# Inverse roots of token norms made by ScalarE alone, and a reordered tile feed, in a two-block network on one NeuronCore

## The chip, the cores and the metric

The kernel runs on one core of one Trainium2 chip. TensorE (PE) multiplies into eight PSUM banks of 128 x 512 floats, VectorE (DVE) and ScalarE (ACT) read those banks and on-chip memory, and GpSimd (POOL) and SyncE (SP) mostly issue transfers. The metric is device time in microseconds, from one launch; lower is better.

## The reference, cut to what matters

The network has a first block of four layers (attention, gated convolution, a second kind of attention, attention again) and a second block of two layers (a gMLP and long-convolution mixer, then attention, each followed by a SwiGLU). Nearly every layer begins with a norm over the 1024 channels of each token:

```python
def rmsnorm(x, g):
    xf = x.astype(jnp.float32)
    y = xf * lax.rsqrt(jnp.mean(xf * xf, axis=-1, keepdims=True) + EPS)
    return (y * g.astype(jnp.float32)).astype(x.dtype)

def modulate(x, g, shift, scale):
    return rmsnorm(x, g) * (1 + scale) + shift
```

There are 512 tokens (`LATENT`), and in the second block 256 context tokens beside them (`BOTH`). The normed tokens are then multiplied by a weight matrix.

## The kernel before, in words

Tokens lie along the free dimension and channels along the 128 partitions, so the 1024 channels are eight tiles (`KT`) of 128 x 512 (for `BOTH` sixteen, 128 x 512 and 128 x 256 by turns). A product is made in three passes of a rounded format: an operand is split into a high part and the low remainder, and PE adds high x high, high x low, low x high (lines 410 to 412). Weights come in slots of 1 MB, two slots by turns: ACT makes a slot's high part (`take_high`, line 384) and DVE its low part (`take_low`, line 390). `SplitPairs.load` on SP fetches a slot's next chunk only when that slot's low part is done.

The stages are programs with one instruction list for each engine, written out by hand, with semaphores between them; each engine runs its list in order. Between stages all engines meet, and the rows name that wait PEq. A split norm (`SplitNorm`) goes like this. The squares of the tokens are summed over the channels by a PE product with a constant matrix, into bank 7 (512 tokens) and bank 6 (256 tokens). In the layers called `summed` here this sum has already been made at the end of the stage before, by `TailSquares`, whose squares run on ACT between its slot work. Then the inverse root is made: DVE reads the bank and adds epsilon (line 668, `take_means`), ACT takes the square root (line 632, `take_roots`), DVE takes the reciprocal (line 675, `invert`). Before a function of another set ACT loads a table (`ACT_TABLE_LOAD`).

After that the `Feed` makes the tiles. DVE builds tile y, normed and scaled, into a ring of four places (line 599); ACT copies it to its high part (line 312); DVE makes the low part (line 334, or 332 where the shift is added in the same step). PE waits for the low part of channel tile kt before its products with kt, in the first pass over a slot; the second pass over the same slot finds all tiles ready. In what follows, m0, m1, ... are the builds, L0, L1, ... the low parts. The order on DVE in the feed is m0 m1 m2 L0 m3 L1 m4 L2 and so on. Slot 0's halves are usually made at the end of the stage before (`halve_ahead`); slot 1's high part is on ACT directly behind the roots, and slot 1's low part on DVE directly behind the reciprocal where the norm makes its own squares, or behind the tiles where it is `summed`.

Eleven places are touched by the change. Split norms that make their own squares: the first layer (A0), the first SwiGLU (`feed_forward`, `BOTH`) and the second attention's projection (`project_q`, `BOTH`). `Summed` split norms: layers B, C, A1 and the second SwiGLU. A layer norm in `output_b`, the end of the B layer, with its own code. `filter_spectra`, the stage ahead of the gMLP, which makes the statistics for it (`Statistics`) between its own work. The gMLP itself, whose norm is given these statistics and only feeds tiles. And `final_norm` with class `Norm`. The feed is also used by the three layer outputs with transposed heads (`SplitTurn`).

Of the kernel before, what the change touches and what calls it, by code (L numbers as in the profile page):

```python
# [11 lines left out]
ALU = mybir.AluOpType  # L12
# [24 lines left out]
def layout(entries):  # L37
    at, out = 0, {}
    for name, width in entries:
# [12 lines left out]
)  # L52
CON, CON_COLS = layout([("ones", P), ("mean", P), ("ident", P), ("rot64", P), ("rot128", P), ("one_row", 31 + P),
                        ("four_rows", 12 + P), ("two_rows", 4 + P), ("inv_n", 1), ("length", 2)])
# [56 lines left out]
class Core:  # L111


    def __init__(self, nc, ctx):
# [7 lines left out]
        self.rstd = self.sb("rstd", TOK)  # L122
        self.ps = [ctx.enter_context(nc.psum_tensor(f"bank{b}", [P, BANK], F32)) for b in range(8)]
# [169 lines left out]
class Feed:  # L293
# [21 lines left out]
    def vector(self, k, dve):  # L315
# [10 lines left out]
        for y in range(3):  # L326
            build(y)
        for y, place in enumerate(self.places):
# [6 lines left out]
            ins.then_inc(low.sem, 1)  # L335
            build(y + 3)
# [185 lines left out]
class Norm:  # L522
# [5 lines left out]
    def scalar(self, k, act, u):  # L528
        squares, root, shifted, normed = (k.named(n) for n in ("squares", "root_ready", "shifted", "normed"))
# [5 lines left out]
        for r, (c, n) in enumerate(self.ranges):  # L535
            act.wait_ge(k.drained[7 - r], u.full(7 - r))
            act.activation(k.root[:, c:c + n], k.rstd[:, c:c + n], ACT.Sqrt).then_inc(root.sem, 1)  # L537
# [20 lines left out]
    def vector(self, k, dve, u):  # L558
        root, inverse, normed = (k.named(n) for n in ("root_ready", "rstd_ready", "normed"))
        for r, (c, n) in enumerate(self.ranges):  # L560
            dve.wait_ge(k.filled[7 - r], u.full(7 - r))
            dve.tensor_scalar(k.rstd[:, c:c + n], k.ps[7 - r][:, 0:n], EPS, None, ALU.add)\  # L562
               .then_inc(k.drained[7 - r], 1)
        for r, (c, n) in enumerate(self.ranges):
            dve.wait_ge(root.sem, root.at(r + 1))
            dve.reciprocal(k.rstd[:, c:c + n], k.root[:, c:c + n]).then_inc(inverse.sem, 1)  # L566
# [12 lines left out]
    def counts(self):  # L579
        n = KT * len(self.ranges)  # L580
        return dict(squares=n, root_ready=len(self.ranges), rstd_ready=len(self.ranges), normed=n,
                    **({"shifted": n} if self.shift else {}))


class SplitNorm:
# [33 lines left out]
    def square(self, k, act):  # L619
        squares, added = k.named("squares"), k.named("square_added")  # L620
# [7 lines left out]
    def take_roots(self, k, act, u):  # L628
        root = k.named("root_ready")
        for r, (c, n) in enumerate(self.ranges):  # L630
            act.wait_ge(k.drained[7 - r], self.full(u, r))
            act.activation(k.root[:, c:c + n], k.rstd[:, c:c + n], ACT.Sqrt).then_inc(root.sem, 1)
# [18 lines left out]
    def vector(self, k, dve, u):  # L651
        self.k, self.dve = k, dve
        if not self.given:
            self.take_means(k, dve, u)
        halve_first(k, dve, u, "take_low", self.phase, 0)
        if not self.given:
            self.invert(k, dve)
        if not (self.summed or self.given):
            halve_first(k, dve, u, "take_low", self.phase, 1)
        self.feed.vector(k, dve)  # L660
        if self.summed or self.given:
            halve_first(k, dve, u, "take_low", self.phase, 1)
        u.add(self.banks())

    def take_means(self, k, dve, u):
        for r, (c, n) in enumerate(self.ranges):
            dve.wait_ge(k.filled[7 - r], self.full(u, r))
            dve.tensor_scalar(k.rstd[:, c:c + n], k.ps[7 - r][:, 0:n], EPS, None, ALU.add)\
               .then_inc(k.drained[7 - r], 1)

    def invert(self, k, dve):
        root, inverse = k.named("root_ready"), k.named("rstd_ready")
        for r, (c, n) in enumerate(self.ranges):
            dve.wait_ge(root.sem, root.at(r + 1))
            dve.reciprocal(k.rstd[:, c:c + n], k.root[:, c:c + n]).then_inc(inverse.sem, 1)
# [7 lines left out]
    def counts(self):  # L683
        n, r = len(self.order), len(self.ranges)
        return dict(**self.feed.counts(), **({} if self.given else dict(root_ready=r, rstd_ready=r)),
# [3 lines left out]
class Statistics(SplitNorm):  # L689
# [37 lines left out]
    def counts(self):  # L727
        n, r = len(self.order), len(self.ranges)
        return dict(root_ready=r, rstd_ready=r, squares=n, square_added=n - r)
# [9 lines left out]
class TailSquares:  # L739
# [10 lines left out]
    def scalar(self, act):  # L750
        k, p = self.k, self.phase

        def square(u, i, s):
            for t in range(2):
                b, f = p.bank(s, t), 4 * i + 2 * s + t
                act.wait_ge(k.drained[b], u.full(b, i))
# [1132 lines left out]
def output_b(k, w, G, CV, out, follow, lit):  # L1889

    res = Residual(out)
    centred, squares, added, root, inverse, scaled, active = (k.named(n) for n in (
        "centred", "squares", "square_added", "root_ready", "rstd_ready", "normed", "activated"))
    tile = [slice(kt * LAT, (kt + 1) * LAT) for kt in range(KT)]
    u = [k.uses.copy() for _ in range(4)]
    with ExitStack() as ctx:
# [43 lines left out]
        def _(act):  # L1940
# [5 lines left out]
            halve_first(k, act, u[2], "take_high", out, 0)  # L1946
            act.wait_ge(k.drained[6], u[2].full(6))
            act.activation(k.root[:, 0:LAT], k.rstd[:, 0:LAT], ACT.Sqrt).then_inc(root.sem, 1)
# [11 lines left out]
        def _(dve):  # L1960
# [5 lines left out]
            dve.wait_ge(k.filled[6], u[3].full(6))  # L1966
            dve.tensor_scalar(k.rstd[:, 0:LAT], k.ps[6][:, :], EPS, None, ALU.add).then_inc(k.drained[6], 1)
            halve_first(k, dve, u[3], "take_low", out, 0)
            dve.wait_ge(root.sem, root.at(1))
            dve.reciprocal(k.rstd[:, 0:LAT], k.root[:, 0:LAT]).then_inc(inverse.sem, 1)  # L1970
# [2038 lines left out]
```

## Time and profile before

| what | value |
|---|---|
| median of 3 runs | 3489.56 us (3489.02 to 3490.71) |
| the profiled execution | 3496.51 us, its span 3494.7 us |
| PE busy, share of the span | 3192.0 us, 91% |
| DVE busy | 1876.4 us, 54% |
| ACT busy | 1124.4 us, 32% |
| mean granted TensorE clock | 0.961 |

The span runs from the first to the last instruction. The profiled execution is 7 us above the median of the timed runs. PE is the engine with the least idle time; what the other engines do costs time where PE waits for it.

### The profile page before, as it was taken

The numbers are of one execution on the slowest core, as the hardware profiler recorded it, in microseconds if no ns is written. First come the engines' busy times: TensorE is split into PE (matmuls) and PEld (weight loads), VectorE is DVE, ScalarE is ACT, GpSimd is POOL, SyncE is SP. The second block draws the span as 40 slices with busy tenths as digits, with TensorE's granted clock in tenths as the row PEclk, the third lists the DMA queues.
The fourth block names the chain that finished last, engine by engine and source line by source line (L and its number), as shares of the span: only waits on it lengthen the run. The fifth ranks groups of instructions, "written<-read, shape, count | busy, mean of one in ns | idle before, by whom it ended". The sixth has DMA issues, their size and how long they took to land. (4 is left out here: it accounts for less than half of the span.)

```text
span 3494.7 us, 39262 instructions
## 1 busy us (share of the span) xinstructions
PE 3192.0 (91%) x15464; PEld 2504.9 (72%) x15464; DVE 1876.4 (54%) x2778; ACT 1124.4 (32%) x2065; POOL 133.2 (4%) x154
## 2 busy tenths in 40 slices
PE   6998897998899888898999888899999789989997
PEld 4876664666678653497888557688888667767875
DVE  4647698544663866614243898445253555442333
ACT  3346323355332822322122222321212144532221
POOL 0000000100100000001000120000000100000000
PEclk9999999999999999899999999999999899999999
DMA  4223212211321421221111215124142411122221
GB/s 147 85 61 134 78 59 85 85 48 38 138 96 59 127 103 72 85 76 46 61 60 42 89 61 181 73 90 139 60 151 84 150 57 30 65 74 95 96 90 55
DMA packets 57151, 299.18 MB, mean 86 GB/s; under 512 B 8375, under 2 KB 8631, under 8 KB 31080
## 3 DMA queue, kind: packets, MB, share of 16 engines
q1 hardware_dynamic: 46744, 259.90, 21.0%
q0 software_dynamic: 10256, 37.23, 3.3%
q8 instruction: 99, 1.62, 0.2%
q14 instruction: 52, 0.43, 0.0%
HBM read 269.05 MB, written 15.73 MB: 81 GB/s over the span
## 5 line engine op out<-in xcount | busy, mean ns | idle before, releaser
L410 PE MATMUL bank<-high,slot_high 128*128 128x512 f32 (+1 forms) x3344 | 1240.5, 371 | 137.2 <-DVE low L334 78.3
L411 PE MATMUL bank<-low,slot_high 128*128 128x512 f32 (+1 forms) x3344 | 1228.2, 367 | 0.0
L412 PE MATMUL bank<-high,slot_low 128*128 128x512 f32 (+1 forms) x3344 | 1225.2, 366 | 0.0
L390 DVE TENSOR_TENSOR slot_low<-slot,slot_high 128x2048 fp32r<-128x2048 f32 (+1 forms) x172 | 390.3, 2270 | 979.3 <-ACT slot_high L384 979.2
L410 PEld LDWEIGHTS bank<-high,slot_high 128*128 128x128 f32 x3344 | 636.2, 190 | 273.5 <-issue 120.7
L384 ACT ACTIVATE slot_high<-slot 128x2048 fp32r<-128x2048 f32 (+1 forms) x172 | 325.4, 1893 | 1364.4 <-PE bank L412 1171.2
L411 PEld LDWEIGHTS bank<-low,slot_high 128*128 128x128 f32 x3344 | 638.3, 191 | 109.8 <-issue 4.5
L412 PEld LDWEIGHTS bank<-high,slot_low 128*128 128x128 f32 x3344 | 635.8, 190 | 108.8
L1093 DVE TENSOR_REDUCE least<-bank 128x1 f32<-128x128 f32 (+2 forms) x224 | 105.2, 504 | 131.8 <-PE bank L3408 51.8
L1144 ACT ACTIVATE prob<-bank,least 128x128 f32<-128x128 f32 (+2 forms) x224 | 121.2, 555 | 36.9 <-DVE least L1097 29.9
L449 PE MATMUL bank<-slot_high,low 128*128 128x256 f32 x448 | 125.7, 280 | 0.0
L448 PE MATMUL bank<-slot_low,high 128*128 128x256 f32 x448 | 125.7, 280 | 0.0
L447 PE MATMUL bank<-slot_high,high 128*128 128x256 f32 x448 | 125.6, 280 | 0.0
L1531 DVE SCALAR_TENSOR_TENSOR X<-bank,mod,X 128x512 f32<-128x512 f32 x112 | 67.3, 648 | 62.2 <-PE bank L412 62.1
L837 DVE CUSTOM_DVE_ANT_0 whole<-whole,cond_wide,vec 128x1024 f32<-128x1024 f32 x56 | 71.3, 1281 | 35.7 <-DMA whole<-in_mod 35.7
L3180 PE MATMUL bank<-h_turned,h_table 128*128 128x512 f32 x160 | 76.1, 631 | 14.3 <-DVE h_folded L3261 4.7
L1227 PE MATMUL bank<-k_now,q_now 128*128 128x128 f32 (+3 forms) x256 | 80.9, 443 | 6.4 <-DMA k_now<-a_qk 4.2
L447 PEld LDWEIGHTS bank<-slot_high,high 128*128 128x128 f32 x448 | 85.4, 191 | 0.3
L448 PEld LDWEIGHTS bank<-slot_low,high 128*128 128x128 f32 x448 | 84.9, 190 | 0.3
L449 PEld LDWEIGHTS bank<-slot_high,low 128*128 128x128 f32 x448 | 84.9, 190 | 0.0
L3199 PE MATMUL bank<-h_table,h_packed 128*128 128x256 f32 (+1 forms) x384 | 72.5, 350 | 9.1 <-DVE h_packed L3289 9.1
L3199 PEld LDWEIGHTS bank<-h_table,h_packed 128*128 128x128 f32 x384 | 64.7, 195 | 19.7 <-DVE h_packed L3289 10.9
(382 smaller groups left out, 3809.2 us busy)
## 6 DMA issues: line engine op xcount, KB each, us to landing
slot<-in_gu SPq DMA_DIRECT2D x44, 1024.0 KB, 4.7
slot<-in_a_in SPq DMA_DIRECT2D x32, 1024.0 KB, 4.8
whole<-in_mod POOLq DMA_DIRECT2D x56, 512.0 KB, 3.6
slot<-in_e_rest SPq DMA_DIRECT2D x16, 1024.0 KB, 4.8
slot<-in_down SPq DMA_DIRECT2D x16, 1024.0 KB, 4.8
spectra<-f_spectrum SPq DMA_DIRECT2D x12, 1024.0 KB, 3.8
h_spectrum<-spectra SPq DMA_DIRECT2D x12, 1024.0 KB, 5.0
mod_raw<-in_mod SPq DMA_DIRECT2D x22, 512.0 KB, 5.5
```

What stands on the lines that cost most here:

```text
L384: act.activation(k.slot_high[s][:, 0:n], k.slot[s][:, 0:n], ACT.Copy).then_inc(k.high[s], 1)
L390: dve.tensor_tensor(k.slot_low[s][:, 0:n], k.slot[s][:, 0:n], k.slot_high[s][:, 0:n].bitcast(F32), ALU.subtract).then_inc(k.low[s], 1)
L410: pe.matmul(out, wh, xh, start=kt == 0, stop=False)
L411: pe.matmul(out, wh, xl, start=False, stop=False)
L412: mm = pe.matmul(out, wl, xh, start=False, stop=kt == self.kt - 1)
L447: pe.matmul(out, xh, wh, start=kt == 0, stop=False)
L448: pe.matmul(out, xh, wl, start=False, stop=False)
L449: mm = pe.matmul(out, xl, wh, start=False, stop=kt == self.kt - 1)
L1093: ins = dve.tensor_reduce(self.least[:, 2 * x + y:2 * x + y + 1], bank, AX.X, ALU.min)
L1144: act.activation(self.prob[x % 2][m][:, c:c + n], bank, ACT.Exp, bias=self.least[:, one:one + 1], scale=-1.0, accum_out=self.total[:, 2 * ...
L1227: return pe.matmul(bank[:, 0:n], q_now[hh][m][:, q * P:(q + 1) * P], k_now[hh][m][:, c:c + n], start=True, stop=stop)
L3199: mm = pe.matmul(k.ps[q % 2][:, parity * m:(parity + 1) * m], tiles[:, src:src + P], table[n][:, at:at + m], start=(f, kind) == (0, 0), st ...
```

## The change

The inverse root is made by ACT alone, from the bank: Ln of the scaled mean plus scaled epsilon, then Exp of minus a half of it, with a constant that takes the scale back out. The addition and the reciprocal on DVE are gone. A one-column Ln (`warm_log`) is put ahead of the squares so that its table is loaded there. Slot 1's low part follows the tiles everywhere, and the feed builds two tiles ahead of L0 rather than three; the third is built behind L0. In the filter stage PE waits for banks 6 and 7 to be read before its first transform (they were read by an engine ahead of it before).

```diff
+    def warm_log(self, act):
+
+        act.activation(self.warm[:, self.warmed:self.warmed + 1], self.c("eps", 1), ACT.Ln)
+        self.warmed += 1
...
-        for y in range(3):
+        for y in range(2):
             build(y)
...
             ins.then_inc(low.sem, 1)
+            if y == 0:
+                build(2)
             build(y + 3)
...
     def square(self, k, act):
+        k.warm_log(act)
...
     def take_roots(self, k, act, u):
...
+            act.wait_ge(k.filled[7 - r], self.full(u, r))
+            act.activation(k.root[:, c:c + n], k.ps[7 - r][:, 0:n], ACT.Ln, bias=k.c("eps", 1),
+                           scale=LOG_SCALE).then_inc(k.drained[7 - r], 1)
+        for r, (c, n) in enumerate(self.ranges):
             act.wait_ge(k.drained[7 - r], self.full(u, r))
-            act.activation(k.root[:, c:c + n], k.rstd[:, c:c + n], ACT.Sqrt).then_inc(root.sem, 1)
+            act.activation(k.rstd[:, c:c + n], k.root[:, c:c + n], ACT.Exp, bias=k.c("unscale", 1),
+                           scale=-0.5).then_inc(inverse.sem, 1)
...
     def vector(self, k, dve, u):
         self.k, self.dve = k, dve
-        if not self.given:
-            self.take_means(k, dve, u)
         halve_first(k, dve, u, "take_low", self.phase, 0)
         if not self.given:
-            self.invert(k, dve)
-        if not (self.summed or self.given):
-            halve_first(k, dve, u, "take_low", self.phase, 1)
+            self.await_inverse(k, dve)
         self.feed.vector(k, dve)
-        if self.summed or self.given:
-            halve_first(k, dve, u, "take_low", self.phase, 1)
+        halve_first(k, dve, u, "take_low", self.phase, 1)
         u.add(self.banks())
...
+                if f == 0:
+                    k.warm_log(act)
                 act.wait_ge(k.drained[b], u.full(b, i))
...
+                if x == 0:
+                    for b in (7, 6):
+                        pe.wait_ge(k.drained[b], u[0].full(b))
...
-            stats.take_means(k, dve, u[1])
             dve.wait_ge(tables_in.sem, tables_in.at(80))
...
-                    stats.invert(k, dve)
+                    stats.await_inverse(k, dve)
```

The last four pieces are `TailSquares.square` and three places of `filter_spectra`. `Norm` and the layer norm of `output_b` get the same Ln and Exp in place of the same add, root and reciprocal; `Norm` gets a `warm_log`, `output_b` and `Statistics` none.

How the lists of instructions change, at three places. On ACT, from the meeting of the engines at the head of layer C (line 2085, now 2087) to the first tiles; `root` and `rstd` are the statistics, `slot_high` the slot's high part. Before:

```order
L2085 UNCONDITIONAL_BRANCH [waits barrier_Pool_Activation_PE_DVE_SP_release]
L632 ACT_TABLE_LOAD
L632 ACTIVATE root<-rstd 128x512 [waits drained7]
L384 ACTIVATE slot_high_10<-slot_5 128x2048 [waits landed1,filled3]
L312 ACTIVATE high<-whole 128x512 [waits tile_made] x8
```

The same stretch now:

```order
L2087 UNCONDITIONAL_BRANCH [waits barrier_Pool_Activation_PE_DVE_SP_release]
L641 ACTIVATE root<-bank,con 128x512 [waits filled7]
L645 ACT_TABLE_LOAD
L645 ACTIVATE rstd<-root,con 128x512 [waits drained7]
L393 ACTIVATE slot_high_11<-slot_5 128x2048 [waits landed1,filled3]
L319 ACTIVATE high<-whole 128x512 [waits tile_made] x8
```

The table load, which stood ahead of the wait, now stands between the two functions, and the slot's high part still stands ahead of the first tile's.

On DVE, the head of the first SwiGLU, where the tiles are 512 and 256 wide by turns; `mod_gain` is the scale of the tiles, `mod` the shift. Before:

```order
L668 TENSOR_SCALAR rstd<-bank 128x512 [waits filled7]
L668 TENSOR_SCALAR rstd<-bank 128x256 [waits filled6]
L675 RECIPROCAL rstd<-root 128x512 [waits root_ready]
L675 RECIPROCAL rstd<-root 128x256 [waits root_ready]
L390 TENSOR_TENSOR slot_low_221<-slot_5,slot_high_219 128x2048 [waits slot_high1,rstd_ready]
L599 SCALAR_TENSOR_TENSOR whole<-X,mod_gain,rstd 128x512
L599 SCALAR_TENSOR_TENSOR whole<-X,mod_gain,rstd 128x256
L599 SCALAR_TENSOR_TENSOR whole<-X,mod_gain,rstd 128x512
L332 SCALAR_TENSOR_TENSOR low<-whole,mod,high 128x512 [waits tile_high]
```

The same stretch now, with the end of the tiles behind the line of dots:

```order
L607 SCALAR_TENSOR_TENSOR whole<-X,mod_gain,rstd 128x512 [waits rstd_ready]
L607 SCALAR_TENSOR_TENSOR whole<-X,mod_gain,rstd 128x256
L339 SCALAR_TENSOR_TENSOR low<-whole,mod,high 128x512 [waits tile_high]
L607 SCALAR_TENSOR_TENSOR whole<-X,mod_gain,rstd 128x512
L607 SCALAR_TENSOR_TENSOR whole<-X,mod_gain,rstd 128x256
...
L339 SCALAR_TENSOR_TENSOR low<-whole,mod,high 128x512 [waits tile_high]
L339 SCALAR_TENSOR_TENSOR low<-whole,mod,high 128x256 [waits tile_high]
L399 TENSOR_TENSOR slot_low_222<-slot_5,slot_high_220 128x2048 [waits slot_high1]
```

Five instructions have gone from the head of the list, one of them (slot 1's low part) to the end of the tiles, and one build has gone behind L0.

On ACT, the end of the whole program, in `final_norm`; `H` holds the squares. Before:

```order
L534 ACTIVATE H<-X 128x512 x8
L537 ACT_TABLE_LOAD
L537 ACTIVATE root<-rstd 128x512 [waits drained7]
```

And now:

```order
L153 ACT_TABLE_LOAD
L153 ACTIVATE warm<-con 128x1
L544 ACTIVATE H<-X 128x512 x8
L547 ACTIVATE root<-bank,con 128x512 [waits filled7]
L550 ACT_TABLE_LOAD
L550 ACTIVATE rstd<-root,con 128x512 [waits drained7]
```

One table load now stands ahead of the squares, and one between Ln and Exp.

## Rows read from the trace of the kernel before

**Rows 1.** What PE waited for: total us, times, longest.

```profile
PE bank L410 <- DVE low L334: 78.3, 24, 15.0
```

**Rows 2.** Head of layer C in order of time: start us, us, instruction, idle before it.

```profile
652.91 1.28 ACT L632 ACT_TABLE_LOAD   x1 [1.47 <-PEq L1896]
...
654.74 1.89 ACT L384 ACTIVATE slot_high<-slot 128x2048 fp32r<-128x2048 f32 x1
654.87 3.35 DVE L675 RECIPROCAL rstd<-root 128x512 f32<-128x512 f32 x1 [1.22 <-ACT root L632]
...
660.25 0.68 DVE L334 TENSOR_TENSOR low<-whole,high 128x512 fp32r<-128x512 f32 x1
660.85 0.74 DVE L599 SCALAR_TENSOR_TENSOR whole<-X,vec,rstd 128x512 f32<-128x512 f32 x1
...
661.08 0.77 PE L410 MATMUL bank<-high,slot_high 128*128 128x512 f32 x1 [8.45 <-DVE low L334]
```

**Rows 3.** Groups of instructions on ACT by shape: count, busy us, mean ns.

```profile
L312 ACT ACTIVATE high<-whole 128x512 fp32r<-128x512 f32 x72 | 45.1, 629 | 45.0 <-DVE whole L599 25.4 <-DVE whole L1617 5.2 <-DVE whole L1935 4.9
L1952 ACT ACTIVATE b_conv<-b_conv,vec 128x512 f32<-128x512 f32 x8 | 5.4, 722 | 1.1 <-DVE b_conv L1973 1.1
L1289 ACT ACTIVATE b_gate<-bank,vec 128x512 f32<-128x512 f32 x8 | 5.3, 683 | 28.7 <-PE bank L412 28.6
```

**Rows 4.** Head of layer A0 in order of time.

```profile
25.78 0.69 DVE L668 TENSOR_SCALAR rstd<-bank 128x512 f32<-128x512 f32 x1 [8.73 <-PE bank L643]
...
31.97 2.29 DVE L390 TENSOR_TENSOR slot_low<-slot,slot_high 128x2048 fp32r<-128x2048 f32 x1
...
36.16 0.68 DVE L334 TENSOR_TENSOR low<-whole,high 128x512 fp32r<-128x512 f32 x1
```

**Rows 5.** Head of layer A1 in order of time.

```profile
931.07 1.28 ACT L632 ACT_TABLE_LOAD   x1 [1.47 <-PEq L1686]
...
940.49 0.69 DVE L334 TENSOR_TENSOR low<-whole,high 128x512 fp32r<-128x512 f32 x1
```

**Rows 6.** Head of the first SwiGLU in order of time.

```profile
2186.22 1.76 ACT L625 ACTIVATE whole<-X 128x512 f32<-128x512 f32 x4 [15.97 <-PEq L2732]
...
2198.86 1.02 DVE L668 TENSOR_SCALAR rstd<-bank 128x512 f32<-128x512 f32 x2 [12.93 <-PE bank L643]
...
2209.17 0.75 DVE L332 SCALAR_TENSOR_TENSOR low<-whole,mod,high 128x512 fp32r<-128x512 f32 x1
```

**Rows 7.** Layer norm in `output_b` in order of time.

```profile
587.29 0.69 DVE L1967 TENSOR_SCALAR rstd<-bank 128x512 f32<-128x512 f32 x1 [3.77 <-PE bank L1917]
...
592.85 5.36 ACT L1952 ACTIVATE b_conv<-b_conv,vec 128x512 f32<-128x512 f32 x8 [1.10 <-DVE b_conv L1973]
...
601.38 0.68 DVE L334 TENSOR_TENSOR low<-whole,high 128x512 fp32r<-128x512 f32 x1
```

**Rows 8.** Filter stage in order of time, at the reciprocal and one round later.

```profile
1332.46 4.96 DVE L675 RECIPROCAL rstd<-root 128x512 f32<-128x512 f32 x2
1333.06 1.88 PE L2910 MATMUL bank<-f_w,f_hidden 128*128 128x512 f32 x4
...
1338.19 7.37 PE L2910 MATMUL bank<-f_w,f_hidden 128*128 128x512 f32 x12 [3.26 <-DVE f_forward L2995]
...
1365.17 7.75 PE L2910 MATMUL bank<-f_w,f_hidden 128*128 128x512 f32 x16
```

**Rows 9.** Final norm in order of time.

```profile
3480.20 0.69 DVE L562 TENSOR_SCALAR rstd<-bank 128x512 f32<-128x512 f32 x1 [9.92 <-PE bank L553]
...
3484.97 5.39 DVE L570 SCALAR_TENSOR_TENSOR H<-X,vec,rstd 128x512 f32<-128x512 f32 x8
```

**Rows 10.** Stretches: length, busy us (instructions), granted PE clock, DMA share, GB/s.

```profile
661.08:665.00 3.92, 3.92 (x9) 2.85 (x10) 3.92 (x7) 1.89 (x3) 0.00 (x0) 0.50 0.00 0
2187.00:2192.00 5.00, 5.00 (x10) 2.71 (x11) 0.00 (x0) 2.96 (x7) 0.22 (x1) 0.66 0.90 338
2796.00:2801.00 5.00, 4.95 (x15) 2.91 (x16) 0.00 (x0) 3.84 (x9) 0.76 (x2) 1.00 0.84 313
```

More of the change, by code:

```diff
@@ L528, in scalar @@
     def scalar(self, k, act, u):
-        squares, root, shifted, normed = (k.named(n) for n in ("squares", "root_ready", "shifted", "normed"))
+        squares, inverse, shifted, normed = (k.named(n) for n in ("squares", "rstd_ready", "shifted", "normed"))
+        k.warm_log(act)
         n_r = len(self.ranges)
@@ L558, in vector @@
     def vector(self, k, dve, u):
-        root, inverse, normed = (k.named(n) for n in ("root_ready", "rstd_ready", "normed"))
+        inverse, normed = (k.named(n) for n in ("rstd_ready", "normed"))
         for r, (c, n) in enumerate(self.ranges):
[L561 to L566, printed above, removed]
             dve.wait_ge(inverse.sem, inverse.at(r + 1))
@@ L628, in take_roots @@
     def take_roots(self, k, act, u):
-        root = k.named("root_ready")
+        inverse = k.named("rstd_ready")
+        for r, (c, n) in enumerate(self.ranges):
+            act.wait_ge(k.filled[7 - r], self.full(u, r))
+            act.activation(k.root[:, c:c + n], k.ps[7 - r][:, 0:n], ACT.Ln, bias=k.c("eps", 1),
+                           scale=LOG_SCALE).then_inc(k.drained[7 - r], 1)
         for r, (c, n) in enumerate(self.ranges):
             act.wait_ge(k.drained[7 - r], self.full(u, r))
-            act.activation(k.root[:, c:c + n], k.rstd[:, c:c + n], ACT.Sqrt).then_inc(root.sem, 1)
+            act.activation(k.rstd[:, c:c + n], k.root[:, c:c + n], ACT.Exp, bias=k.c("unscale", 1),
+                           scale=-0.5).then_inc(inverse.sem, 1)
     def tensor(self, k, pe, u):
@@ L652, in vector, with await_inverse @@
         self.k, self.dve = k, dve
-        if not self.given:
-            self.take_means(k, dve, u)
         halve_first(k, dve, u, "take_low", self.phase, 0)
         if not self.given:
-            self.invert(k, dve)
-        if not (self.summed or self.given):
-            halve_first(k, dve, u, "take_low", self.phase, 1)
+            self.await_inverse(k, dve)
         self.feed.vector(k, dve)
-        if self.summed or self.given:
-            halve_first(k, dve, u, "take_low", self.phase, 1)
+        halve_first(k, dve, u, "take_low", self.phase, 1)
         u.add(self.banks())
[L665 to L675, printed above, removed]
+    def await_inverse(self, k, dve):
+        inverse = k.named("rstd_ready")
         dve.wait_ge(inverse.sem, inverse.at(len(self.ranges)))
@@ L1891, in output_b @@
     res = Residual(out)
-    centred, squares, added, root, inverse, scaled, active = (k.named(n) for n in (
-        "centred", "squares", "square_added", "root_ready", "rstd_ready", "normed", "activated"))
+    centred, squares, added, inverse, scaled, active = (k.named(n) for n in (
+        "centred", "squares", "square_added", "rstd_ready", "normed", "activated"))
     tile = [slice(kt * LAT, (kt + 1) * LAT) for kt in range(KT)]
@@ L1946, in _ @@
             halve_first(k, act, u[2], "take_high", out, 0)
+            act.wait_ge(k.filled[6], u[2].full(6))
+            act.activation(k.root[:, 0:LAT], k.ps[6][:, :], ACT.Ln, bias=k.c("eps", 1),
+                           scale=LOG_SCALE).then_inc(k.drained[6], 1)
             act.wait_ge(k.drained[6], u[2].full(6))
-            act.activation(k.root[:, 0:LAT], k.rstd[:, 0:LAT], ACT.Sqrt).then_inc(root.sem, 1)
+            act.activation(k.rstd[:, 0:LAT], k.root[:, 0:LAT], ACT.Exp, bias=k.c("unscale", 1),
+                           scale=-0.5).then_inc(inverse.sem, 1)
             halve_first(k, act, u[2], "take_high", out, 1)
@@ L1980, in _ @@
             u[3].add([7])
-    k.end(u, **tail.counts(), **mod.counts(), centred=KT, squares=KT, square_added=KT - 1, root_ready=1, rstd_ready=1, normed=KT, activated=KT,
+    k.end(u, **tail.counts(), **mod.counts(), centred=KT, squares=KT, square_added=KT - 1, rstd_ready=1, normed=KT, activated=KT,
           **feed.counts())
```

18 lines of the change are left out of this document (10 added, 8 removed).

## The prediction

> **What bounds the kernel now.** I read the list of waits first. PE is busy for nine tenths of the span, so only its idle time can be won. The largest entry of it is the wait of the first pass over a slot for the tiles' low parts [rows 1]: 78.3 us in 24 waits, one of them 15 us long. The timeline of one stage head, layer C, shows how such a wait comes about [rows 2]. All engines are released at 652.91, the sum of squares already lies in its bank, and PE stands idle for 8.45 us until 661.08. In between lie a table load of 1.28, a root, the reciprocal of 3.35, three builds and L0. ACT makes slot 1's high part (1.89) beside the reciprocal, so there it costs nothing. Then PE follows DVE: it waits tile by tile, because a build and a low part together (0.74 and 0.68, a little overlapped) take as long as PE's three products or longer. Only from about the sixth tile on, when the builds are used up and the low parts follow one another, does PE run freely. Two things follow. What counts is the start of L0, less what the change puts behind L0 on DVE. And a gain here lasts, since PE's own products come next.
>
> **The new chain.** It starts at T, where the bank is full and ACT is free. None of its functions are in the trace, so I take the nearest rows [rows 3]. Ln reads a bank with a column as bias, as the gate's function does: 0.68. Exp reads on-chip memory with a column as bias: 0.72. The list of instructions puts a table load between them: 1.28 [rows 2]. Slot 1's high part then stands on ACT ahead of the first tile's high part, and nothing covers it any longer: 1.89 [rows 2] and 0.63 [rows 3]. L0 begins at T + 0.68 + 1.28 + 0.72 + 1.89 + 0.63 = T + 5.20. DVE has m0 and m1 ready by then (Exp ends at T + 2.68, and two builds take 1.5). Bounds: with the plain 0.63 for both functions the chain is 0.14 shorter; with 0.2 more on each, 0.4 longer.
>
> **B, C and the second SwiGLU.** In C, L0 moves from 660.25 to 652.91 + 5.20 = 658.11 [rows 2], 2.14 earlier. From it comes off m2, which now stands behind L0: 0.74. That leaves 1.40. The other two heads repeat the pattern, with the same 7.34 us from release to L0: 3 x 1.40 = 4.2.
>
> **A1.** Here the add on DVE waited for a transfer of the lambda vectors; ACT no longer depends on that. L0 stood 940.49 - 931.07 = 9.42 behind the release [rows 5]: 9.42 - 5.20 - 0.74 = 3.5.
>
> **A0.** The add began at 25.78, L0 at 36.16 [rows 4]. The one-column Ln delays the squares; its table load takes the place of another in front of them. It has no row; I take 0.2, between nothing and 0.63. Slot 1's low part, 2.29 between reciprocal and tiles, leaves this stretch. L0 now: 25.78 + 0.2 + 5.20 = 31.18, 4.98 earlier, less m2: 4.2.
>
> **First SwiGLU and projection of Q.** The squares are the first thing that ACT does there [rows 6], and now a table load and the one-column Ln stand ahead of them: 1.28 + 0.2 = 1.5 on the path. Ln and Exp run twice, the second time over 256 columns, which I estimate at two thirds (0.45 and 0.48). From the old add's start to L0: 1.5 + 5.20 + 0.45 + 0.48 = 7.63, against 2209.17 - 2198.86 = 10.31 [rows 6]. That is 2.68, less 0.74: 1.94, and as much in the projection, whose rows have the same distance: 3.9. One thing comes off. PE's rest before the squares becomes 1.5 longer, and the clock may fall. After equal rests, 5 us of squares ran at a mean granted clock of 0.66 in the first SwiGLU and 1.00 in the projection [rows 10]. A fall in the projection costs 5 x 0.34 = 1.7; I take it as happening, and zero as the other bound.
>
> **Slot 1's low part, moved at these three heads.** Behind it on DVE stand only the next slot's work and evacuations that come later. PE needs it after its second pass over slot 0, which starts with the last tile: 24 products at about 0.22 (half of the 3.92 / 9 = 0.44 that they take at a granted clock of 0.50 [rows 10]), 5.2 us, against 2.29. So it is covered; uncovered it would cost 2.29 at each. SP's fetch of slot 1's second chunk goes out later by the tiles' ten or so us. PE comes to that chunk after the two slots of 48 products, 21 us, and the queue has nothing in between that is due earlier.
>
> **Layer norm in `output_b`.** The add began at 587.29 [rows 7]. ACT has Ln, load and Exp done at 587.29 + 2.68 = 589.97, the slot's high part at 591.86, the table of the gate function at 593.14. Its eight functions (5.36) started at 592.85 before [rows 7], so they now end at 598.5 and not at 598.2. The first high part ends at 599.13, and L0 starts there instead of at 601.38: 2.25, less m2 0.74: 1.5. So here ACT, not DVE, sets the pace.
>
> **Filter stage.** The reciprocals of the two statistics, 4.96 us, stood on DVE ahead of the evacuation that PE waited for: four products, 3.26 idle, twelve more in 7.37 [rows 8]. One round later the same sixteen run through in 7.75. Without the reciprocals the end moves from 1338.19 + 7.37 = 1345.56 to 1333.06 + 7.75 = 1340.81: 4.75. The lower bound is the idle time alone, 3.26. The Ln and Exp here lie in time in which ACT has nothing to do; PE's new wait for the banks is for an Ln that ends some 20 us ahead.
>
> **Final norm.** Table load and one-column Ln ahead of the squares: 1.5 later. Then 2.68 in place of add, root and reciprocal, which took 3484.97 - 3480.20 = 4.77 [rows 9]: 4.77 - 2.68 - 1.5 = 0.6.
>
> **The rest.** The four other feeds (the gMLP and three outputs) get the order m0 m1 L0. DVE waits for the first high part where m1 is shorter than it: 0.3 in the gMLP, whose m1 has 256 columns, nothing in the others; bound 0.74 at each. The one-column Ln of the four `TailSquares` lies on ACT between two slots' high parts, where PE works for 10 us on a slot; hidden. Uncovered, they would cost 1.5 each.
>
> **Sum.** 4.2 + 3.5 + 4.2 + 3.9 - 1.7 + 1.5 + 4.75 + 0.6 - 0.3 = 20.7 us. Against the profiled execution (span 3494.7, 3496.51 with what lies around it) that is 3475.8. The runs' median is 7 us below that execution; I take the difference from it: 3489.56 - 20.7 = 3468.9. The forecast is 3469, faster by 0.6%. About 0.2%, 7 us, is what a measurement of this kernel can tell from no change. Its own range, from the bounds (functions 0.14 shorter or 0.4 longer at nine places, the filter stage 1.5 less, the clock 1.7 either way at three squares, feeds up to 2.7 worse): 3462 to 3477.
>
> **Rivals.**
>
> *A table switch costs more than its load.* Exp needs Ln's result, and a function behind a load may have to wait as long again. Against it: in C the load ends at 654.19 and the slot's high part, with a root ahead of it, starts at 654.74 [rows 2], which leaves no room. If it were so, 1.28 at nine chains and three loads ahead of squares, 15.4, would be lost: a gain of 5, 3484, no difference that can be told. The Trainium skill, in ScalarE: Activation LUTs, section What ACT_TABLE_LOAD costs, gives 1283 ns for the load and about 1380 ns of drain behind it for every switch. By its figure the loss would be 16.6, an estimate; the load's 1.28 agrees with the trace, the drain shows in no row of it. Chance 0.04.
>
> *Ln and Exp need only one load.* Then 1.28 at nine chains, 11.5, comes on top: 3457. Against it stands the list of instructions, which has a load between them everywhere. The Trainium skill, in the same page under Table sets: the hidden batching unit, says that one set holds both. Chance 0.02.
>
> *The clock stays low: slower than before.* After 8.45 us of rest PE starts at a granted clock of 0.50, that is 1.2 of 2.4 GHz, and it is still there 3.9 us later [rows 10]. Today that costs nothing, since the tiles set the pace. With m2 and m3 between L0 and L1 PE gets a new hole of about 0.7 us behind the first three products. If the clock then stayed down through the second pass, 24 products would take 0.44 instead of 0.22: 5.3 at each of eight heads, 42 us, and the sum would turn to +21: 3511. It decides against the change from about half of that on, some twelve products at the low level at every head. For it speaks that the trace of before has no such hole at this place; against it, that some 7 us pass between the first products and the sixth tile, nearly twice the 3.9 for which the clock has been shown low. Chance 0.03.
>
> *Part of the gain is taken back.* Slot 1's low part or its fetch comes late after all (3 x 2.29), the fall of the clock comes at more heads, or a later transfer does not move along: a gain of 7 to 13, around 3479. Chance 0.11.
>
> **How the numbers follow.** Forecast 0.80, the rivals 0.04, 0.02, 0.03 and 0.11. The forecast's range and some of the last rival make 8 in 10: 3460 to 3477. Faster by over 0.2%: 0.80 + 0.02 + 0.11, less a little for the edge, 0.92. Within 0.2%: 0.05. Slower: 0.03.
>
> **What would show it.** Ln, load and Exp end 2.7 us behind each release, and L0 starts 5.2 behind it in B, C and A1. PE's waits for L0 in B and C are 6.3 instead of 8.45. The sixteen products of the filter stage run without a hole. The projection's squares show a clock under 1. It is wrong if Exp starts later than 2 us after Ln, if the first tile's high part does not stand behind slot 1's, or if PE waits at the second slot of a head.

## The result, and the profile after

| | before | changed | ratio, 95% interval |
|---|---|---|---|
| median of 14 runs each, us | 3488.78 (3483.32 to 3491.66) | 3479.14 (3474.23 to 3484.06) | 0.9977 (0.9970 to 0.9984) |
| the profiled execution, us | 3496.51 | 3478.48 | |
| its span, us, and granted clock | 3494.7, 0.961 | 3476.7, 0.966 | |

The kernel became faster by 0.23%, 9.6 us between the medians. The forecast was 20.7 us and 3469, with a range from 3460 to 3477: both missed. The two profiles differ by 18.0 us; against its 14 runs the profile of before lies above the longest, so the pair flatters the change.

The chain itself came out as described. The head of layer C, in order of time on ACT, DVE and PE [rows 2]:

```profile
645.80 0.69 ACT L641 ACTIVATE root<-bank,con 128x512 f32<-128x512 f32 x1 [1.49 <-PEq L1898]
646.50 1.28 ACT L645 ACT_TABLE_LOAD   x1
647.80 0.72 ACT L645 ACTIVATE rstd<-root,con 128x512 f32<-128x512 f32 x1
648.43 1.89 ACT L393 ACTIVATE slot_high<-slot 128x2048 fp32r<-128x2048 f32 x1
648.55 1.42 DVE L607 SCALAR_TENSOR_TENSOR whole<-X,vec,rstd 128x512 f32<-128x512 f32 x2 [4.91 <-ACT rstd L645]
650.23 1.13 ACT L319 ACTIVATE high<-whole 128x512 fp32r<-128x512 f32 x2
650.87 0.69 DVE L341 TENSOR_TENSOR low<-whole,high 128x512 fp32r<-128x512 f32 x1 [0.90 <-ACT high L319]
...
651.71 0.77 PE L419 MATMUL bank<-high,slot_high 128*128 128x512 f32 x1 [6.21 <-DVE low L341]
```

Ln, the load and Exp take 2.72 from 645.80; L0 starts 5.07 behind T (forecast 5.20), and PE stands for 6.21 instead of 8.45. A1 has the same 5.07, and PE's wait for the low parts as a whole fell from 78.3 [rows 1, 5] to 62.8:

```profile
922.26 0.69 ACT L641 ACTIVATE root<-bank,con 128x512 f32<-128x512 f32 x1 [1.49 <-PEq L1688]
...
927.33 0.69 DVE L341 TENSOR_TENSOR low<-whole,high 128x512 fp32r<-128x512 f32 x1 [0.31 <-ACT high L319]
```

```profile
PE bank L419 <- DVE low L341: 62.8, 30, 12.5
```

The filter stage has lost its hole: sixteen products in one piece where 1.88, a hole of 3.26 and 7.37 stood [rows 8].

```profile
1322.69 7.75 PE L2912 MATMUL bank<-f_w,f_hidden 128*128 128x512 f32 x16
```

The layer norm in `output_b` goes from its Ln to L0 in 594.00 - 582.35 = 11.65, where the add stood 14.09 ahead of it [rows 7], and the final norm from its Ln to the first scaled tile in 2.75 instead of 4.77 [rows 9]:

```profile
582.35 0.69 ACT L1950 ACTIVATE root<-bank,con 128x512 f32<-128x512 f32 x1 [1.44 <-PE bank L1919]
...
594.00 0.69 DVE L341 TENSOR_TENSOR low<-whole,high 128x512 fp32r<-128x512 f32 x1
...
3463.96 0.69 ACT L547 ACTIVATE root<-bank,con 128x512 f32<-128x512 f32 x1 [5.31 <-PE bank L567]
...
3466.71 5.39 DVE L578 SCALAR_TENSOR_TENSOR H<-X,vec,rstd 128x512 f32<-128x512 f32 x8 [14.00 <-ACT rstd L550]
```

So these places gained about what was forecast, and yet half of the gain is missing in the times. To find where, the starts of the same ACT and DVE instructions in both traces were subtracted (the lead of the changed kernel, median over stretches of 25 us). It steps up at each head. But it also sinks slowly in three stretches in which no instruction was touched: by 2.4 in the first products of A0 (50 to 200), by 3.1 in those of A1 (925 to 1125), and by 4.0 in the first SwiGLU, from 21.4 at 2250 to 17.4 at 2675. In the last of them PE is busy without a break at a granted clock of 1.00 in both, and still gets through fewer products. The stretch of 400 us, first in the profile of before, then in that of the changed kernel (length, busy us with the count of products for PE, weight loads, DVE, ACT, POOL, granted clock, DMA share, GB/s):

```profile
2240.00:2640.00 400.00, 400.00 (x2287) 349.11 (x2286) 174.35 (x240) 78.22 (x92) 19.00 (x36) 1.00 0.32 111
```

```profile
2240.00:2640.00 400.00, 400.00 (x2266) 347.36 (x2265) 173.67 (x236) 77.52 (x90) 18.99 (x36) 1.00 0.32 108
```

21 products of 175 ns are 3.7 us. One thing differs for these products: the address of their tiles. The change allocates `warm`, 16 columns, ahead of all later tiles. In the addresses that the two builds give, 231 tiles lie 64 bytes further on (the high tiles of the first SwiGLU at 71744 instead of 71680), and the other 41 keep their place, the slots among them. The two new constants move nothing: they fit into the space up to the next tile.

### The profile page after: what moved, and what is told of

Read it like the earlier page. It is cut to its first block and busy times, and to the rows that moved or that the text cites. A ratio compares the mean times of both kernels' runs of the same rounds, so it can differ in the third digit from the quotient of the medians.

```text
span 3476.7 us, 39263 instructions
## 1 busy us (share of the span) xinstructions
PE 3197.4 (92%) x15464; PEld 2503.5 (72%) x15464; DVE 1834.9 (53%) x2752; ACT 1143.0 (33%) x2094; POOL 131.7 (4%) x154
## 5 line engine op out<-in xcount | busy, mean ns | idle before, releaser
L419 PE MATMUL bank<-high,slot_high 128*128 128x512 f32 (+1 forms) x3344 | 1243.1, 372 | 118.8 <-DVE low L341 62.8
```

The lines of the kernel that those rows point to most:

```text
L419: pe.matmul(out, wh, xh, start=kt == 0, stop=False)
```

## The experiments

Each ratio is to runs of the kernel before that were taken with it on the same chip; "unshifted" means the layout of before, "shifted" that of the changed kernel. The median of before was 3487.62 beside the runs e1 to e4, 3488.35 beside g1 to g4 and 3490.56 beside h1 to h4. So where two medians of different groups are subtracted, the difference is uncertain by up to 3 us, and the ratios say more.

**e1: the kernel before again.** No edit.

> The kernel before, unchanged, profiled a second time. The changed kernel was 18.0 us shorter than before between the two profiles (3496.51 to 3478.48), but only 9.6 between the medians (3488.78 to 3479.14). Theory A, the first profile of before was a long execution: this one lies near 3488, its granted clock nearer 0.966 than 0.961, and against it the stage heads show a smaller gain than the 18 us. Theory B, products run slower in the changed kernel: the products of the first SwiGLU (2250 to 2740) take 172.4 ns again, as in the first profile of before, against 174 in the changed kernel; by A alone this number varies between runs of one kernel.

3490.14 in one run, span 3488.4, clock 0.963. Part of A holds: the first profile was 6.3 longer than this one, in steps of 1 to 2 us (at 1520, 1640, 2200 and 2920). B holds too: the products of the first SwiGLU have the pace of the first profile again.

```profile
2240.00:2640.00 400.00, 400.00 (x2288) 349.09 (x2287) 176.24 (x240) 78.45 (x92) 18.98 (x36) 1.00 0.32 109
```

**e2: the kernel before with the layout of the changed one.**

```diff
-                        ("four_rows", 12 + P), ("two_rows", 4 + P), ("inv_n", 1), ("length", 2)])
+                        ("four_rows", 12 + P), ("two_rows", 4 + P), ("inv_n", 1), ("eps", 1), ("unscale", 1), ("length", 2)])
...
         self.rstd = self.sb("rstd", TOK)
+        self.warm, self.warmed = self.sb("warm", 16), 0
```

> The kernel before, with nothing but the 16 extra columns and the two extra constants allocated and not used, so that every tile behind them lies 64 bytes further on, as in the changed kernel. If the place of the tiles costs TensorE time (theory B, layout): products of 174 ns in the first SwiGLU, and 3 to 6 us slower than before. If not (theory A, chance between executions): same time within 2 us, and 172 ns or whatever the second profile of before shows.

3502.33 (3499.26 to 3504.38) against 3487.62: ratio 1.0038 (1.0026 to 1.0051), 14.7 us slower, more than expected. No instruction was added. The pace is that of the changed kernel:

```profile
2240.00:2640.00 400.00, 400.00 (x2265) 347.36 (x2265) 173.31 (x238) 75.77 (x89) 19.00 (x36) 1.00 0.32 109
```

**e3: the changed kernel in the layout of before.**

```diff
-                        ("four_rows", 12 + P), ("two_rows", 4 + P), ("inv_n", 1), ("eps", 1), ("unscale", 1), ("length", 2)])
+                        ("four_rows", 12 + P), ("two_rows", 4 + P), ("inv_n", 1), ("eps", 1), ("unscale", 1), ("length", 2), ("warm", 4)])
...
-        self.warm, self.warmed = self.sb("warm", 16), 0
+        self.warmed = 0
...
-        act.activation(self.warm[:, self.warmed:self.warmed + 1], self.c("eps", 1), ACT.Ln)
+        act.activation(cols(self.con, CON["warm"] + self.warmed % 4, 1), self.c("eps", 1), ACT.Ln)
```

> The changed kernel with the one-column results written into the unused end of the constants, so that every tile lies where it did before. Theory B, layout: 3 to 6 us faster than the changed kernel, ratio to before about 0.9963, products of the first SwiGLU back at 172.4 ns. Theory A: ratio 0.9973 as for the changed kernel, about 3479.

3468.91 (3465.09 to 3476.85): ratio 0.9947 (0.9935 to 0.9960), 18.7 us faster than before and 10.2 faster than the changed kernel; its interval and that of the changed kernel do not meet. Its profile has the pace of before:

```profile
2240.00:2640.00 400.00, 400.00 (x2288) 349.09 (x2287) 176.24 (x240) 78.46 (x92) 19.00 (x36) 1.00 0.33 111
```

e2 and e3 settle theory B, layout: either way round, the place of the tiles is worth 10 to 15 us. They also give two pairs in which only the computation differs, and one in which only the layout does. The lead in us, at places of the earlier kernel's time:

| place | e1 to e3 (unshifted) | e2 to changed (shifted) | e3 to changed (the shift alone) |
|---|---|---|---|
| 50, behind the head of A0 | 3.9 | 4.2 | 0.8 |
| 200, end of A0's first products | 3.9 | 4.2 | -1.5 |
| 650, behind the head of C | 11.4 | 7.4 | -2.5 |
| 925, behind the head of A1 | 14.7 | 11.2 | -1.9 |
| 1125, end of A1's first products | 14.7 | 11.1 | -5.0 |
| 1325, ahead of the filter stage's gain | 16.2 | 12.0 | -5.5 |
| 1350, behind it | 21.1 | 16.7 | -5.5 |
| 2250, behind the head of the first SwiGLU | 22.6 | 21.1 | -6.3 |
| 2675, end of the first SwiGLU | 22.7 | 21.1 | -10.3 |
| 3100, behind the head of the second SwiGLU | 20.9 | 23.7 | -9.7 |

With equal layouts the lead is flat inside the three stretches; with the shift alone it sinks by 2.3, 3.1 and 4.0 in them, 9.4 of the 9.7. The rest are single steps of 1 to 2 us, of either sign.

The slope is not made of waits that come and go. From 2400 to 2500 the starts of the products repeat in rounds of twelve, and every round takes 2.100 us in e3 and 2.119 to 2.120 in the changed kernel, though in e3 the DMA share goes from 0.00 to 0.34 and DVE's busy time from 0 to 4.25 us between stretches of 10 us. A collision of TensorE with the traffic of other engines, a rival to the address itself, would come and go with that traffic; it is not seen.

**e4: slot 1's high part last.**

```diff
             self.take_roots(k, act, u)
-        halve_first(k, act, u, "take_high", self.phase, 1)
         self.feed.scalar(k, act)
+        halve_first(k, act, u, "take_high", self.phase, 1)
```

> The changed kernel with slot 1's high part made on ScalarE behind the high parts of the tiles instead of ahead of them (1.89 us) at every head that goes through the common normaliser. If L0 gates the heads as the prediction's chain has it: L0 at T + 3.2 instead of T + 5.1, and 1.9 us gained at each of 8 heads (A0, A1, B, C, two SwiGLUs, projection of Q, and as far as the high part was ahead there): 10 to 15 us faster than the changed kernel, ratio to before near 0.9935. Rival, the tiles' pace decides and not the first: PE falls behind DVE again from the second tile on, and only m2's 0.7 per head is left, 0 to 5 us. Second rival: slot 1's low part comes too late for PE's second slot and 2 to 3 us per head are lost again.

3475.66 (3472.60 to 3479.63): ratio 0.9963 (0.9950 to 0.9976), 3.5 below the changed kernel's median; the two intervals meet, so the times alone do not show this gain. L0 in C starts 4.20 behind T (647.20 to 651.40), not 3.2. The expectation left DVE out: m0 and m1 end 1.45 behind Exp, and L0 stands in line behind them. So of the 1.89 only 5.07 - 4.20 = 0.87 had been exposed, and the first rival's 0 to 5 us is what was seen.

```profile
647.20 0.69 ACT L641 ACTIVATE root<-bank,con 128x512 f32<-128x512 f32 x1 [1.49 <-PEq L1898]
...
649.95 1.41 DVE L607 SCALAR_TENSOR_TENSOR whole<-X,vec,rstd 128x512 f32<-128x512 f32 x2 [4.91 <-ACT rstd L645]
...
651.40 0.69 DVE L341 TENSOR_TENSOR low<-whole,high 128x512 fp32r<-128x512 f32 x1
```

**g1: a gap of 64 bytes in the first SwiGLU alone.** e3, and:

```diff
     with ExitStack() as ctx:
+        if layer == 0:
+            k.sb("ff_gap", 16, ctx)
         op = Operand(k, ctx, width)
```

> The changed kernel in the layout of before, with 16 unused columns (64 bytes) ahead of the operand tiles of the first SwiGLU alone; every other stage keeps its place. If the place of these tiles sets the pace of TensorE there: 228 products per 40 us from 2240 to 2680 instead of 230 to 231, 4 to 5 us lost in this stage, and the products of A0 and A1 as fast as without the shift (3469 + 4 = 3473 to 3474 in all). If the slow products come from elsewhere (the one-column results, the tables, the clock): 230 to 231 products, and about 3469.

3470.83 in one run. The loss of pace is confined to this stage: the lead against e3 is 1.6 at 1325, 1.7 at 2200 and -2.8 at 2675, so 4.5 go in this stage and nothing in A1. A round of twelve products takes 2.120 us.

```profile
2240.00:2640.00 400.00, 400.00 (x2265) 347.37 (x2264) 176.28 (x240) 77.49 (x92) 19.09 (x36) 1.00 0.33 111
```

**g2: the same gap with 512 bytes** (128 instead of 16 columns).

> As the one before, with 128 unused columns (512 bytes) ahead of the first SwiGLU's operand. If what counts is the address modulo some boundary (up to 512 bytes): 230 to 231 products per 40 us again, no loss. If any move is bad here (the distance to the slots, which stay where they are): 228, and 4 to 5 us lost.

3471.69 in one run, and the pace of the unshifted layout, so not any move is bad. The 2.8 above e3 are in steps elsewhere (2.1 at 1200, 1.3 at 1625, 1.0 at 1950), where nothing differs.

```profile
2240.00:2640.00 400.00, 400.00 (x2288) 349.10 (x2287) 176.25 (x240) 78.50 (x92) 19.08 (x36) 1.00 0.32 109
```

**g3: the changed kernel, all tiles 128 bytes on.**

```diff
-        self.warm, self.warmed = self.sb("warm", 16), 0
+        self.warm, self.warmed = self.sb("warm", 32), 0
```

> The changed kernel with 32 instead of 16 columns for the one-column results, so that all tiles behind them lie 128 instead of 64 bytes further on than before. If a boundary of 128 bytes counts: the pace and the time of the unshifted kernel, 3469, ratio to before 0.9947. If a coarser boundary or the distance counts: slow products at one or more of A0, A1 and the first SwiGLU, and 3472 to 3480.

3477.01 (3472.90 to 3487.16): ratio 0.9971 (0.9961 to 0.9982). The pace of the first SwiGLU is now better than before, but A0 loses 2.6 (lead against e3 at 50 and 225), A1 3.0, and the second SwiGLU, which 64 bytes had not touched, 1.2. A boundary of 128 bytes does not explain this; which place is good differs from stage to stage. A round of twelve products takes 2.093 to 2.094 us.

```profile
2240.00:2640.00 400.00, 400.00 (x2294) 350.90 (x2294) 175.11 (x238) 77.53 (x90) 18.99 (x36) 1.00 0.33 110
```

**g4: e3 and e4 together.** Both edits above.

> The changed kernel in the layout of before, and slot 1's high part on ScalarE behind the tiles' high parts. The two gains add if they are independent: 3468.9 less the 0.87 per head that the profile showed at four to six heads, 3464 to 3466, ratio to before about 0.9935. By the chain of the prediction alone (1.9 per head) it would be 3455 to 3459. If the time of the unshifted kernel was luck, it lies at 3472 or above.

3464.13 (3460.30 to 3469.24): ratio 0.9933 (0.9920 to 0.9947), 4.8 below e3, at the upper edge of what the 0.87 per head gives and far from the 1.9 per head. Its interval meets that of e3, but the lead against e3 steps up by 0.8 at the head of C, 1.5 at the first SwiGLU and 0.9 at the second. Against the changed kernel, 0.9977 (0.9970 to 0.9984), the two edits together are clear.

**h1: three tiles built ahead again.** e3, and:

```diff
-        for y in range(2):
+        for y in range(3):
             build(y)
...
-            if y == 0:
-                build(2)
             build(y + 3)
```

> The changed kernel in the layout of before, with three tiles built ahead of the first low part again instead of two. The prediction took m2 (0.74 per head) off each gain because it stands behind L0 now. If the order of m2 and L0 decided that, this kernel would start L0 later and lose nothing in the end. In the profile of the changed kernel DVE is idle for 0.90 between m1 and L0, so m2 fits in there: L0 at the same time, DVE done 0.74 earlier at each head, and 4 to 6 us faster than the unshifted kernel's 3468.9, 3463 to 3465. If the order makes no difference to the end: 3467 to 3470.

3464.11 (3459.93 to 3468.54): ratio 0.9931 (0.9918 to 0.9945), 4.8 below e3. The two intervals meet here too; the lead against e3 steps up by 0.6 at the head of C, 1.3 at the first SwiGLU and 0.6 at the second. m2 fits into the wait for the first high part: L0 starts 5.08 behind T, as in the changed kernel, with m2 done.

```profile
642.40 0.69 ACT L639 ACTIVATE root<-bank,con 128x512 f32<-128x512 f32 x1 [1.49 <-PEq L1896]
...
645.16 2.08 DVE L605 SCALAR_TENSOR_TENSOR whole<-X,vec,rstd 128x512 f32<-128x512 f32 x3 [4.91 <-ACT rstd L643]
...
647.48 0.69 DVE L341 TENSOR_TENSOR low<-whole,high 128x512 fp32r<-128x512 f32 x1 [0.24 <-ACT high L319]
```

e4 and h1 fit one account: from Exp on DVE has eight builds and eight low parts to do, and both edits shorten the time that it stands still in between (0.90 in the changed kernel, 0.24 in h1, none in e4).

**h2: slot 1's low part back ahead of the tiles.** e3, and:

```diff
+        if not (self.summed or self.given):
+            halve_first(k, dve, u, "take_low", self.phase, 1)
         self.feed.vector(k, dve)
-        halve_first(k, dve, u, "take_low", self.phase, 1)
+        if self.summed or self.given:
+            halve_first(k, dve, u, "take_low", self.phase, 1)
```

> The changed kernel in the layout of before, with slot 1's low part back ahead of the tiles at A0, the first SwiGLU and the projection of Q (the other heads had it behind already). The prediction has 2.29 per head for the move, covered by PE's second pass: L0 1.0 to 2.3 later at three heads, as far as DVE waits for the first high part anyway, 3 to 7 us slower than the unshifted kernel, 3472 to 3476. If the move had brought nothing (or slot 1's low part had become late behind the tiles): 3467 to 3470 or faster.

3477.01 (3475.06 to 3480.24): ratio 0.9967 (0.9956 to 0.9978), 8.1 above e3 between the medians and 7.0 by the ratios, whose intervals just meet. L0 of A0 starts 8.28 behind T instead of 5.07, 3.2 later: the low part begins only when slot 1's high part is done, so m0 and m1 are pushed behind both. In the lead against e3 that costs 1.9 at A0, 3.2 at the first SwiGLU and 1.8 at the projection of Q, 6.9 together; the rest is in single steps in stages that do not differ. The 1.8 is the least certain: over the projection's squares the clock was 0.67 here and 1.00 in e3.

```profile
25.12 0.69 ACT L641 ACTIVATE root<-bank,con 128x512 f32<-128x512 f32 x1 [1.01 <-PE bank L657]
...
29.75 2.29 DVE L399 TENSOR_TENSOR slot_low<-slot,slot_high 128x2048 fp32r<-128x2048 f32 x1 [3.31 <-ACT slot_high L393]
31.96 1.41 DVE L607 SCALAR_TENSOR_TENSOR whole<-X,vec,rstd 128x512 f32<-128x512 f32 x2
...
33.40 0.69 DVE L341 TENSOR_TENSOR low<-whole,high 128x512 fp32r<-128x512 f32 x1
```

**h3: 64 bytes between the high and the low tiles of the first SwiGLU.** e3, and (the new argument `gap` is 0 elsewhere):

```diff
         self.high = k.sb("high", tiles * stride, ctx, dt=F32R)
+        if gap:
+            k.sb("gap", gap, ctx)
         self.low = k.sb("low", tiles * stride, ctx, dt=F32R)
...
-        op = Operand(k, ctx, width)
+        op = Operand(k, ctx, width, gap=16 if layer == 0 else 0)
```

> The layout of before, with 64 bytes between the high and the low tiles of the first SwiGLU's operand, so that the high tiles keep their place and the low tiles and all behind them move. If the distance between what TensorE reads one after another counts, or the place of the low tiles or of the hidden layer: 228 products per 40 us. If only the place of the operand's high tiles counts: 230 to 231.

3471.49 in one run. Neither answer as put: the pace is mixed, 232 and 233 products per 40 us from 2240 on, 228 and 229 from 2320 to 2400 and from 2520 to 2600. A round of twelve products takes 2.093 to 2.094 us from 2400 to 2500 and 2.120 from 2340 to 2380.

**h4: 64 bytes ahead of the hidden layer's tiles.** e3, and:

```diff
+        if layer == 0:
+            k.sb("ff_gap", 16, ctx)
         hidden = Operand(k, ctx, width, tiles=most, ring=False)
```

> The layout of before, with 64 bytes between the operand of the first SwiGLU and the tiles of its hidden layer. If the hidden layer's tiles or the evacuation tiles behind them make the slow products: 228 per 40 us, throughout or in the down projections alone (two thirds of the loss in the gate and up products would then be missing). If the operand's tiles do: 230 to 231.

3470.61 in one run. Slow products in the same two stretches (2.120 us a round), in between the pace of e3 (2.100). Those stretches are the down projections, which stream the hidden layer's tiles; the gate and up projections stream the operand's, which kept their place. First e3, then h4, in both stretches:

```profile
2335.00:2375.00 40.00, 40.00 (x231) 34.88 (x230) 24.07 (x36) 4.10 (x3) 3.69 (x7) 1.00 0.47 157
2525.00:2565.00 40.00, 40.00 (x230) 34.91 (x229) 26.71 (x38) 7.45 (x7) 3.17 (x6) 1.00 0.40 133
```

```profile
2335.00:2375.00 40.00, 40.00 (x229) 34.75 (x228) 25.98 (x40) 3.83 (x2) 4.24 (x8) 1.00 0.49 158
2525.00:2565.00 40.00, 40.00 (x228) 34.72 (x228) 23.92 (x35) 7.45 (x7) 3.18 (x6) 1.00 0.39 132
```

So the products go slower or faster by up to a per cent with the address of the tiles that they stream, stage by stage. (In h4 the evacuation tiles behind the hidden layer's moved too; no run moves them alone.) In h3, whose low tiles moved, the gate and up products were even a little faster.

## Why the prediction was wrong

**The step that failed** is the first one, "so only its idle time can be won": it takes everything but the edited instructions, PE's own products above all, to last as long as before. "The rest" lists feeds and one-column instructions, and the sum has no term for the tiles that one line of the diff moves. That term is -10.2 (changed kernel against e3), from A0 2.3, A1 3.1 and the first SwiGLU 4.0. It turned 3469 into 3479. Without it the total held: e3 ran at 3468.9, 18.7 below before, and the two pairs of equal layout differ by 21.6 (3488.4 to 3466.8) and 24.3 (3501.0 to 3476.7) in their spans, against 20.7. That e3 meets 3469 to a tenth is luck: by the terms below, the places named in the sum gave 16.3 in the first pair and 22.7 in the second, and steps elsewhere made up the rest. The trace of before could not price the move: it shows one layout. But the diff showed the allocation, and the bounds should have held something for it. The upper bound does not follow either: the bounds as listed (0.4 at nine places, 1.5, 1.7 at three squares, 2.7) add up to 12.9 above 3468.9, some 3482 and not 3477, while the lower one, 3462, is their plain sum. Such a range would have held the time that came, but none of the listed reasons brought it.

**Its terms**, from the two pairs of equal layout: A0 4.2 forecast, 3.9 and 4.2 measured. B 1.4, 1.6 and 1.5. `output_b` 1.5, 1.8 in both. C 1.4, 1.6 in both. A1 3.5, 3.7 and 3.9. Filter stage 4.75, 4.8 and 4.7, so the lower bound of 3.26 did not bind. Second SwiGLU 1.4, 1.5 in both. Final norm 0.6, 0.7 and 0.6 (2.02 saved behind the bank where 2.09 was forecast). The first SwiGLU's 1.94 was 0.0 and 1.8. The pairs differ there by the clock: over the stage's squares it was 0.66 in before, e2, e3 and the changed kernel and 1.00 in e1. From the first instruction of the normaliser to L0 it took 21.25 in e1, 22.95 in before and e2, and 19.93 and 19.95 in the changed kernel and e3.

**The clock in the projection of Q** fell as taken: granted 0.67 in the changed kernel's squares, 1.00 in e3, which had no fall [rows 10]. Of the eleven profiles with the new chain nine show it, by the same 1.69 between the stage's first instruction and Ln; e3 and g3 do not.

```profile
2781.00:2786.00 5.00, 4.44 (x9) 2.64 (x10) 0.00 (x0) 3.25 (x8) 0.00 (x0) 0.67 0.82 337
```

```profile
2771.00:2776.00 5.00, 4.31 (x13) 2.58 (x14) 0.00 (x0) 4.14 (x11) 0.03 (x1) 1.00 0.87 343
```

From the first instruction of the stage's normaliser to L0 it took 19.94 with the fall and 18.25 without, where before took 21.25: 1.69 for the fall, forecast 1.7. A fall that comes in one execution and not in another is one kind of step by which stages that do not differ come out 1 to 2 us apart. PE had rested as long ahead of the squares both times (3.28), and so it had in before and in e1 ahead of the first SwiGLU's (1.9). Over the whole projection the pairs read -3.3 and +1.1; the forecast was 0.24. At its head alone they read +1.6 without a fall on either side (forecast without one 1.94) and +0.6 with one in the changed kernel alone; the other 4.9 of the first pair went in steps ahead of the head and behind it, where nothing differs.

**The exposed high part of slot 1, and m2.** L0 at T + 5.20 was 5.07. But two prices on the way were not as the sum had them. Most of slot 1's high part lies beside m0 and m1 (e4: 0.87 exposed, not 1.89), and m2 need not have cost its 0.74: in the wait for the first high part there was room for it (h1). Nor does PE wait "tile by tile": in C of before it runs through the first five tiles without a wait, its products 0.43 apart at the low clock, and first waits, for 0.25, at the sixth.

**Slot 1's low part** is covered where it now stands: no wait of PE for a second slot appeared. Back ahead of the tiles it costs 7.0 by the ratios, 6.9 in the lead at the three heads (h2). That 3 x 2.29 gives 6.9 as well is partly chance: the single heads cost 1.9, 3.2 and 1.8, and L0 moves by 3.2 and not 2.29, because the low part also waits for slot 1's high part.

**The rivals.** No drain behind a table load is seen: in C Exp starts 0.02 behind the load's end (647.78 to 647.80). The Trainium skill, in ScalarE: Activation LUTs, section What ACT_TABLE_LOAD costs, gives about 1380 ns of drain for every switch; the trace does not agree. One load for both functions: no, the load stands between them. The clock did not stay low: in C the products start 0.23 apart from 656.23 on, where the fourth tile begins. The last rival, about 3479 with a chance of 0.11, named the time that came, but not the cause: at equal layout the same instructions gained 18.7 and more, so neither the fetch, nor the clock at more heads, nor a late transfer took the gain back.

## What to carry to other kernels

A change that allocates anything ahead of other tiles is two changes; time the computation with the layout held fixed, and the layout alone, before explaining the difference. Two traces compared by the lead of equal instructions show at once which kind a loss is: a step is a wait or a fall of the clock, a slope is a pace. When a chain ends in an engine with a fixed amount of work left (here DVE with eight builds and eight low parts), price an edit by the time that it makes this engine stand idle, not by its place in the chain.

## What the runs showed of the hardware

The address of the tiles that TensorE streams changes its pace by about 1% at a granted clock of 1.00 with PE busy throughout: in the first SwiGLU 2265, 2288 and 2294 products in 400 us when its tiles lie 64, 0 or 512, and 128 bytes further on. The pace is steady: 2.120, 2.100 and 2.093 us for every round of twelve products, whatever DVE and the DMA do meanwhile. The Trainium skill, in SBUF — State Buffer, section SBUF: two separate sides, says that on the engines' side only the port pair that VectorE and GpSimd share causes contention and that PE never waits on anyone. The steady rounds agree with that, and the 4 us lost in this stage, of 10 in the kernel, are therefore put down to the address and not to a collision with other engines' traffic. Why an address is slow stays open: moves of 64 and 128 bytes rank differently in different stages (the first SwiGLU loses 4.0 by 64 and gains 1.4 by 128, the second loses 1.2 by 128 and nothing by 64), 512 bytes were tried in the first SwiGLU alone, and neither the weights' tiles nor the DMA's were moved alone in any run.
